# Cross-attention of a prompt and of eight samples, in one stage instead of two

### What is the reference?

```python
def _cross_attend(h, mk, mv, w_cq, w_co):
    b, t, _ = h.shape                      # prompt: (1, 512), samples: (8, 1)
    q = (h @ w_cq).reshape(b, t, CROSS_HEADS, CROSS_HEAD_DIM) * CROSS_HEAD_DIM ** -0.5   # 4 heads of 512
    s = jnp.einsum('bthe,bmhe->bhtm', q, mk).astype(jnp.float32)                          # 256 memory tokens
    p = jax.nn.softmax(s, axis=-1).astype(mv.dtype)
    o = jnp.einsum('bhtm,bmhe->bthe', p, mv).reshape(b, t, D_MODEL)
    return o @ w_co
```

### Which lines change?

Both stages become one block. After the transposes of prompt unit n (n from 1 to 8) TensorE takes the score products of sample n-1; the samples' softmax runs at units 10 to 12, their products with the value memories run two at a time at units 11 to 14, and their four transposes at unit 15. The samples' sums move to PSUM banks 6 and 7, and the prompt's output tiles alternate between banks 4 and 5, where they had banks 4 to 7. The loads are all issued in the one block: prompt keys, first sample memory, prompt values, then the other fifteen. The scores wait for the keys alone, and the value load is waited for ahead of the first output tiles. The cleared tiles `qz` and `zero` and the output rows `oT` lie in free rows of another buffer. The removed second stage is shown as "..." in part; its products and softmax steps are those that are added above it.

```diff
@@ -1914,23 +1914,41 @@
             mvb = sb(st, "mv2", [128, 2, D])
             ex = sb(st, "x_exp", [128, 2, MEM])
             xT = sb(st, "x_exp_T", [128, 2, 2, SEQ])
+            lone = rows_(24, 3)
+            qz, zero = lone[:, 0:8 * 129], lone[:, 8 * 129:8 * 129 + 512]
+            oT = lone[:, 0:XD]
+            wz = sb(st, "x_w_columns", [128, 560])
+            sc = sb(st, "x_scores", [128, MEM])
+            col = sb(st, "x_softmax_cols", [128, 4])
+            m1, nm, part, inv = [col[:, i:i + 1] for i in range(4)]
+            scale_ = sb(st, "x_scale", [128, 128])
+            S = Steps(sem("xs_dve"), ["qz", "wz", "zero", "q", "m1", "nm", "inv", "scale", "w0", "w1", "rows"] + [f"o{e}" for e in range(4)])
+            scores_done, exp_done, weights_done, rows_done, back_done = [
+                sem(f"xs_{y}") for y in ("scores", "exp", "weights", "rows", "back")]
             mxs = sb(st, "x_max", [128, 2])
             nmx = sb(st, "x_neg", [128, 2])
             rs = sb(st, "x_sum", [128, 2])
             ri = sb(st, "x_inv", [128, 2])
             units = [(h, i) for h in range(XH) for i in range(4)]
-            mkv_in = sem("mkv_in")
+            mk_in, mv_in2 = sem("mk_in"), sem("mv_in2")
             P = Steps(sem("xp_pe"), ["s00"] + [y for n, (h, i) in enumerate(units) for y in
                       ([f"s{units[n + 1][0]}{units[n + 1][1]}"] if n < 15 else []) + [f"t{h}{i}"]
                       + ([f"o{h}{e}" for e in range(4)] if i == 3 else [])])
             A = Steps(sem("xp_act"), [y for h, i in units for y in [f"e{h}{i}", f"t{h}{i}"] + ([f"o{h}{e}" for e in range(4)] if i == 3 else [])])
             W = Steps(sem("xp_dve"), [f"{y}{h}{i}" for h, i in units for y in ("max", "neg", "inv", "w")])
+            def score(n):
+                return ps[:, n % 2, 0:MEM]
+
+            def turned(n):
+                return ps[:, 2 + n % 2, 0:MEM]
+
             with nc.Block() as block:
                 @block.sync
                 def _(sp):
-                    sp.dma_start(mkb[:, :, :], mk_o.rearrange("k p n -> p k n")).then_inc(mkv_in, 16)
-                    sp.dma_start(mvb[:, :, :], mv_o.rearrange("m p n -> p m n")).then_inc(mkv_in, 16)
-                    for n in range(MSLOTS):
+                    sp.dma_start(mkb[:, :, :], mk_o.rearrange("k p n -> p k n")).then_inc(mk_in, 16)
+                    load_memory(sp, 0)
+                    sp.dma_start(mvb[:, :, :], mv_o.rearrange("m p n -> p m n")).then_inc(mv_in2, 16)
+                    for n in range(1, 2 * NS):
                         load_memory(sp, n)
 
                 @block.tensor
@@ -1940,10 +1958,34 @@
                         if n >= 2:
                             pe.wait_ge(A.sem, A.at("e%d%d" % units[n - 2]))
                         for e in range(4):
-                            mm = pe.matmul(ps[:, n % 2, 0:MEM], qc[:, 4 * h + e, i * 128:i * 128 + 128], mkb[:, 4 * h + e, :],
+                            mm = pe.matmul(score(n), qc[:, 4 * h + e, i * 128:i * 128 + 128], mkb[:, 4 * h + e, :],
                                            start=(e == 0), stop=(e == 3))
                         mm.then_inc(P.sem, 1)
-                    pe.wait_ge(mkv_in, 32)
+
+                    def sample_scores(b):
+                        pe.wait_ge(mem_c_in[b % MSLOTS], 16 * (b // MSLOTS + 1))
+                        for e in range(4):
+                            for h in range(XH):
+                                k = 4 * h + e
+                                mm = pe.matmul(ps[32 * h:32 * h + NS, 6, 0:MEM], qz[:, b * 128 + k * NS:b * 128 + k * NS + NS],
+                                               ring[:, b % MSLOTS, k * MEM:(k + 1) * MEM], start=False, stop=False, skip_group_check=True)
+                        mm.then_inc(mem_c_used, 1)
+
+                    def sample_rows(b):
+                        n = NS + b
+                        pe.wait_ge(mem_c_in[n % MSLOTS], 16 * (n // MSLOTS + 1))
+                        for m in range(2):
+                            for h in range(XH):
+                                at = b * 64 + m * 32 + h * NS
+                                mm = pe.matmul(ps[32 * h:32 * h + NS, 7, :], wz[:, at:at + NS],
+                                               ring[:, n % MSLOTS, m * D + h * XD:m * D + h * XD + XD], start=False, stop=False,
+                                               skip_group_check=True)
+                        mm.then_inc(mem_c_used, 1)
+
+                    pe.wait_ge(S.sem, S.at("q"))
+                    for bank_ in (6, 7):
+                        pe.matmul(ps[:, bank_, :], zero[:, 0:128], zero[:, :], start=True, stop=False, skip_group_check=True)
+                    pe.wait_ge(mk_in, 16)
                     scores(0)
                     for n, (h, i) in enumerate(units):
                         if n < 15:
@@ -1952,136 +1994,103 @@
                         if n >= 2:
                             pe.wait_ge(A.sem, A.at("t%d%d" % units[n - 2]))
                         for m in range(2):
-                            mm = pe.transpose(ps[:, 2 + n % 2, m * 128:m * 128 + 128], ex[:, n % 2, m * 128:m * 128 + 128], C("ident"))
+                            mm = pe.transpose(turned(n)[:, m * 128:m * 128 + 128], ex[:, n % 2, m * 128:m * 128 + 128], C("ident"))
                         mm.then_inc(P.sem, 1)
+                        if 1 <= n <= NS:
+                            sample_scores(n - 1)
+                        if n == NS:
+                            pe.matmul(ps[:, 6, 511:512], zero[:, 0:128], zero[:, 0:1], start=True, stop=True).then_inc(scores_done, 1)
+                        if n == 10:
+                            pe.wait_ge(S.sem, S.at("scale"))
+                            for m in range(2):
+                                mm = pe.matmul(ps[:, 6, MEM + m * 128:MEM + m * 128 + 128], sc[:, m * 128:m * 128 + 128], scale_[:, :],
+                                               start=True, stop=True)
+                            mm.then_inc(weights_done, 1)
+                        if n == 11:
+                            pe.wait_ge(S.sem, S.at("w1"))
+                        if 11 <= n <= 14:
+                            sample_rows(2 * n - 22)
+                            sample_rows(2 * n - 21)
+                        if n == 14:
+                            pe.matmul(ps[:, 6, 511:512], zero[:, 0:128], zero[:, 0:1], start=True, stop=True).then_inc(rows_done, 1)
+                        if n == 15:
+                            pe.wait_ge(S.sem, S.at("rows"))
+                            for e in range(4):
+                                mm = pe.transpose(ps[:, 6, e * 128:e * 128 + 128], oT[:, e * 128:e * 128 + 128], C("ident"))
+                            mm.then_inc(back_done, 1)
                         if i == 3:
+                            if h == 0:
+                                pe.wait_ge(mv_in2, 16)
                             pe.wait_ge(A.sem, A.at(f"t{h}3"))
                             for e in range(4):
-                                if h:
-                                    pe.wait_ge(A.sem, A.at(f"o{h - 1}{e}"))
+                                if e >= 2 or h:
+                                    pe.wait_ge(A.sem, A.at(f"o{h}{e - 2}" if e >= 2 else f"o{h - 1}{e + 2}"))
                                 for m in range(2):
-                                    mm = pe.matmul(ps[:, 4 + e, :], mvb[:, m, (4 * h + e) * 128:(4 * h + e) * 128 + 128],
+                                    mm = pe.matmul(ps[:, 4 + e % 2, :], mvb[:, m, (4 * h + e) * 128:(4 * h + e) * 128 + 128],
                                                    xT[:, h % 2, m, :], start=(m == 0), stop=(m == 1))
                                 mm.then_inc(P.sem, 1)
 
                 @block.scalar
                 def _(act):
                     for n, (h, i) in enumerate(units):
+                        if n == 10:
+                            act.wait_ge(S.sem, S.at("nm"))
+                            act.activation(sc[:, :], ps[:, 6, 0:MEM], ACT.Exp, bias=nm, scale=XS, accum_out=part).then_inc(exp_done, 1)
                         act.wait_ge(W.sem, W.at(f"neg{h}{i}"))
-                        act.activation(ex[:, n % 2, :], ps[:, n % 2, 0:MEM], ACT.Exp, bias=nmx[:, n % 2:n % 2 + 1], scale=XS,
+                        act.activation(ex[:, n % 2, :], score(n), ACT.Exp, bias=nmx[:, n % 2:n % 2 + 1], scale=XS,
                                        accum_out=rs[:, n % 2:n % 2 + 1]).then_inc(A.sem, 1)
                         act.wait_ge(P.sem, P.at(f"t{h}{i}"))
-                        act.activation(xT[:, h % 2, :, i * 128:i * 128 + 128], ps[:, 2 + n % 2, 0:256].rearrange("p (a b) -> p a b", a=2),
+                        act.activation(xT[:, h % 2, :, i * 128:i * 128 + 128], turned(n).rearrange("p (a b) -> p a b", a=2),
                                        ACT.Copy).then_inc(A.sem, 1)
                         if i == 3:
                             for e in range(4):
```

(48 more changed lines are left out.)

### What did one profiled run look like?

How to read it: one execution, slowest core, us unless ns; L and a number is a source line. 1 busy time by engine, 2 the same in 40 slices (tenths; PEclk the granted TensorE clock), 3 DMA queues, 4 the chain that set the end, 5 groups by cost and what they waited for, 6 DMA issues and landing times. The chain is left out here.

```text
span 3890.6 us, 80862 instructions
## 1 busy us (share of the span) xinstructions
PE 3495.8 (90%) x34315; PEld 3319.9 (85%) x34315; DVE 1591.0 (41%) x2387; ACT 958.4 (25%) x1224; POOL 60.6 (2%) x86
## 2 busy tenths in 40 slices
PE   7999999676588679899985999999999999999998
PEld 7898999454577678899952999999999999999997
DVE  4232344344766566333211334334334334334335
ACT  3110111135334434222121222112121121121223
POOL 0000000000010000000000000000000000000000
PEclk9999999797799899999997999999999999999999
DMA  4698322595000344322236222222222222222222
GB/s 167 259 355 312 108 86 92 217 401 190 1 0 0 118 174 161 146 86 87 86 141 270 94 79 88 98 88 90 95 88 91 94 88 93 92 88 94 88 90 88
DMA packets 100594, 494.72 MB, mean 127 GB/s; under 512 B 14131, under 2 KB 18485, under 8 KB 64053
## 3 DMA queue, kind: packets, MB, share of 16 engines
q1 hardware_dynamic: 95380, 473.82, 32.8%
q0 software_dynamic: 5024, 18.03, 1.2%
HBM read 471.30 MB, written 20.50 MB: 126 GB/s over the span
## 5 line engine op out<-in xcount | busy, mean ns | idle before, releaser
L2248 PE MATMUL ps<-hf_hi,whi_f 128*128 128x260 f32 x2816 | 569.3, 283 | 17.5 <-DVE bulk L2227 10.6
L2248 PE MATMUL ps<-hf_hi,wlo_f 128*128 128x260 f32 x2816 | 568.9, 284 | 0.0
L2248 PE MATMUL ps<-hf_lo,whi_f 128*128 128x260 f32 x2816 | 568.1, 283 | 0.0
L191 ACT ACTIVATE whi_f<-raw 128x2048 fp32r<-128x2048 f32 x132 | 252.8, 1915 | 957.0 <-PE ps L2248 955.9
L2248 PEld LDWEIGHTS ps<-hf_hi,whi_f 128*128 128x128 f32 x2816 | 435.6, 189 | 19.9 <-DVE bulk L2227 12.1
L2248 PEld LDWEIGHTS ps<-hf_hi,wlo_f 128*128 128x128 f32 x2816 | 435.5, 189 | 0.0
L2248 PEld LDWEIGHTS ps<-hf_lo,whi_f 128*128 128x128 f32 x2816 | 434.4, 189 | 0.0
L195 DVE TENSOR_TENSOR wlo_f<-raw,whi_f 128x2048 fp32r<-128x2048 f32 x132 | 302.6, 2293 | 148.5 <-ACT whi_f L191 148.5
L282 PE MATMUL ps<-h_hi,whi_a 128*128 128x260 f32 x1600 | 329.2, 287 | 33.4 <-DVE h_lo L364 17.8
L282 PE MATMUL ps<-h_hi,wlo_a 128*128 128x260 f32 x1600 | 325.0, 285 | 0.0
L282 PE MATMUL ps<-h_lo,whi_a 128*128 128x260 f32 x1600 | 324.8, 285 | 0.0
(11 more groups left out here) (377 smaller groups left out, 5293.4 us busy)
## 6 DMA issues: line engine op xcount, KB each, us to landing
raw<-w SPq DMA_DIRECT2D x262, 1024.0 KB, 4.8
bulk<-kc SPq DMA_DIRECT2D x128, 512.0 KB, 6.1
page_ring<-vc SPq DMA_DIRECT2D x128, 512.0 KB, 6.0
mem_ring<-mkc SPq DMA_DIRECT2D x8, 2048.0 KB, 17.4
mem_ring<-mvc SPq DMA_DIRECT2D x8, 2048.0 KB, 17.0
qkv<-ev_a POOLq DMA_DIRECT2D x24, 260.0 KB, 2.3
qkv_head<-qkv SPq DMA_DIRECT2D x8, 780.0 KB, 7.6
bulk<-xt SPq DMA_DIRECT2D x4, 1040.0 KB, 8.4
```

The lines of the kernel that those rows point to most:

```text
L191: act.activation(whi[:, u, :], raw[:, u, :], ACT.Copy).then_inc(whi_done, 1)
L2248: mm = pe.matmul(ps[:, 2 * u + s, 0:m], wt[:, wslot, kcol:kcol + 128], t[:, k, a:a + m], start=(first and wt is whi and t is th), stop=(la ...
```

### What were the times without the change?

| what | value |
|---|---|
| median of 3 runs | 3892.47 us |
| the profiled execution's own time | 3892.64 us |
| its span in the trace | 3890.6 us |
| TensorE matmul busy | 3495.8 us (90%) |
| TensorE weight load busy | 3319.9 us (85%) |
| VectorE busy | 1591.0 us (41%) |
| ScalarE busy | 958.4 us (25%) |
| mean DMA rate | 127 GB/s |
| mean granted TensorE clock | 0.957 of full speed |

### Faster or slower?

New time over old: 0.988, so faster.

| | before | after |
|---|---|---|
| median | 3889.26 us (4 runs, 3884.44 to 3893.0) | 3843.33 us (4 runs, 3838.02 to 3847.67) |
| ratio | 1 | 0.988, 95% interval 0.9868 to 0.9892 |
| span of the profiled execution | 3890.6 us | 3842.4 us |
| TensorE matmul busy | 3495.8 us | 3487.6 us |
| mean granted TensorE clock | 0.957 | 0.959 |

The kernel became 45.9 us faster. The forecast was 3851 us, with a range of 3841 to 3862 us.

The account below looks back on a forecast made before the run. Two stages in series: the prompt's bound by TensorE, the samples' 79 us with TensorE waiting for loads. Merging saves 37 us, the earlier score at most 4.5: about 41 us less, 3851 us, 3841 to 3862 in 8 of 10 cases.

Parts of the forecast that it names:

- TensorE had only 39.1 us of products in the samples' stage of 79 us: Samples' stage: TensorE has 20.6 and 18.5 us of products, waits twice for ring loads; products move into the prompt's stage.
- the time taken out would stay out: Behind the two stages: projections that TensorE fills follow, so time taken out here should stay out.
- The samples' cost in the joint stage: Prompt's stage with samples' products put in: 39.1 us of products plus about 3 us softmax; 79 us become some 42.
- The early first score: Start of prompt's scores: waiting only for keys, landing after 8.7 instead of 13.2 us, gives at most 4.5 us more.
- the ring would stay just ahead of its use: Samples' loads: the twelve behind the first four stream under prompt work, the ring staying just ahead of its use.
- two PSUM banks are enough for the output tiles: Prompt's output tiles: two banks instead of four cost little, as a 597 ns copy is shorter than the next tile's four products.
- The way to the other side: Samples' products among the prompt's: run one after another, adding 175 us, ending near 4026 us; called unlikely, slower given 0.02.

### Why was the prediction right, and which of its terms were off?

The main cause of the 45.9 us is that the samples' loads are now hidden. The samples' memories come through a ring of four buffers, and a load waits until the products have used the buffer. In the kernel before, twelve loads of 2 MB, 4.9 us each, streamed in a stage in which TensorE had only the samples' products to do. The change puts the samples' products between the prompt's, so that slots of the ring come free while the prompt's products run, and the loads stream under them: for 70 us TensorE was 99% busy while 372 GB/s came in. Three runs show it. With the twelve loads left out of the kernel before (its samples' outputs are then wrong), it took 3856.8 us against 3890.4, 33.6 us less. With the same loads left out of the changed kernel it took 3838.7 us, 4.7 less than with them. So the loads cost 33.6 us before and 4.7 after, and some 29 us of the gain are their hiding. Without them the change is still worth 18.2 us. With everything in one block but the samples' work still behind the prompt's, the kernel took 3876.6 us, 13.8 us less than before, mostly from the earlier first score and from clearing steps that no longer stand between the stages (12.8 us of the 16.4 that its trace shows). The last 4 us of the 18.2 were not traced to a step.

Point by point:

- That TensorE had only 39.1 us of products in the samples' stage of 79 us, that it waited for loads there, and that the products would fit among the prompt's: right. It did not wait twice but eleven times, for 25.9 us in all. The joint stage, from the last query copy before it to the first product of the projection behind it, fell from 170.8 to 123.2 us.
- That the time taken out would stay out: right within what the traces differ. From the stage's end to the kernel's end it was 1755.3 us before and 1756.9 after.
- The samples' cost in the joint stage was put at 42 us, from 39.1 us of busy time and 3 us for their softmax. It was 36.5 us. Here a term was mis-sized. The busy time of before was stretched by the lower clock. An instruction of 256 columns took 448 ns in the mean and 378 at the shortest, one of 512 columns 777 and 592, and stretches of that stage, waits included, showed a mean granted clock of 0.83 to 0.84:

```profile
L2026 PE MATMUL ps<-mem_ring,x_q_columns x256: 378/379/635, 2056.4 to 2084.5; 128*8 128x256 f32 x128
L2042 PE MATMUL ps<-mem_ring,x_w_columns x128: 592/597/1062, 2088.5 to 2124.0; 128*8 128x512 f32 x128
```

Where TensorE waited little, the products were busy for 32.2 us (the changed kernel), and where it did not wait for data, for 30.3 us (the kernel before without its later loads). The Trainium skill says, under "TensorE: Matmul & The Clock Gate", part 1, that "the default state is throttled, and activity releases the throttle"; the traces agree, with 0.50 granted (1.2 GHz) in the 4 us after the wait for the keys and 1.00 (2.4 GHz) through the busy 70 us. The change saved these 7 us as well, and the forecast missed that.
- The early first score, from waiting for the keys alone, was put at up to 4.5 us less, with a part that might be lost. The score did start 4.8 us earlier, but all of that was lost. With both loads waited for again, the joint stage took 122.4 us, not 123.2. In the changed kernel the second sample's load, queued behind the prompt's values, came 2.6 us too late, and the slower clock behind that wait cost 1.6 us more. The rest of the loss is mostly the prompt's output products, which ran longer at the lower clock behind the last ring wait (30.0 us busy against 28.4). That the early start would bring up to 4.5 us is the step that failed. With both loads waited for, the samples add about 31 us to the joint stage, where the forecast said 42, so the miss here offset about half of that error: the forecast came near partly by luck. It is shown by one trace of each, and the times (3845.5 in one run, 3838.0 to 3847.7 in four) do not part the two.
- That the ring would stay just ahead of its use: nearly. Two waits are left, 2.6 and 2.1 us. Without the twelve loads the stage took 5.4 us less.
- The forecast time, 3851 us, stood on 3892.5 us for the kernel before, which took 3889.3 over four runs. That is 3.2 us of the distance to the measured 3843.3, and the gain of 45.9 in place of 41 is the rest.
- That two PSUM banks are enough for the output tiles: right. The output products waited for nothing (0.0 us idle before, 1.9 us before the change).
- The way to the other side was that the samples' products would lose the overlap of their four heads among the prompt's, for 175 us more. They did not: 16 score products of a sample took 1.91 us, about what four full-height ones of the prompt take (1.99 us). The Trainium skill, "TensorEngine Tiling (Array Packing)", section Tiling Modes, lists four independent tiles of 128x32, and the trace agrees with that factor of four. Its price was mis-sized too. It took 256 products of 448 ns as 115 us in a row, but durations overlap even there: the prompt's 128 score products of 399 ns in the mean were busy for 32.2 us. With one head's products at a time the samples' scores took 36.1 us, and the kernel 3861.9 us.

### What carries over to other kernels?

A stage whose engine waits for a stream is worth merging with a neighbour that needs no stream, and the buffers' releases must be spread through that neighbour: one block with the same loads and the work in the old order gave 13.8 us of 45.9. Price the moved work at the full clock, not by its busy time between waits, which holds the lower clock: scaled by the shortest over the mean instruction, 18.5 us become 15.6 (378 over 448 ns) and 20.6 become 15.7 (592 over 777), and 31.3 in all is an estimate near the 32.2 measured. And an earlier start of the first product is worth only what the next load in line leaves of it; read the whole stage between two marks of one trace.

### What was not expected of the hardware?

- Small products of the four heads in turn, each head in a group of 32 rows of PSUM, gave a factor of four. With four products of one head in a row a sample's 16 took 4.51 us instead of 1.91, and two in a row, in the products with the value memories, cost nothing (14.8 us against 15.3 for all).
- A wait of 2 to 3 us can cost as much again, or nothing more. In the changed kernel both ring waits were followed by a lower granted clock: 0.62 over 4.5 us behind the one of 2.6 us, with 1.6 us of slower products at that sample alone, and 0.66 over 10 us behind the one of 2.1 us. Behind a wait of 2.3 us at the same place, in the kernel with one head's products at a time, it stayed at 1.00.
